# First chunk's scores from unscaled X times the norm's weights, turned half by half; query block three ahead of the second head's columns

## The chip, the cores and the metric
The kernel runs on one core of a Trainium2 chip. The metric is the device time of one execution in microseconds (us), taken as the median of several executions. One further execution of the kernel before was recorded by the hardware profiler; all rows below come from it.

## What is computed
A decoder trunk of two layers over 256 positions of width 1024, in float32. Layer 0 mixes tokens by a state-space layer (S5), layer 1 by dilated window attention. After each mixer comes the same kind of sub-layer, PEER, which decides most of the time:

```
h = rms_norm(x, norm_ffn[i])               # x * rsqrt(mean(x^2) + eps) * gain
q = h @ w_q                                # 8 heads x 2 halves x 128
s = q . sub_keys                           # 128 scores for each half
top 16 of each half; all 256 sums; top 16 of them -> 16 experts a head, 128 a token
gate = softmax(the 16 best sums)
act[e] = h . u_tab[e];   out = sum_e gate[e] * gelu(act[e]) * v_tab[e]
x = x + out
```

An expert is a row of u_tab and a row of v_tab, 8 KB together, and each token has 128 of its own in each of the two layers. These rows are read by gathers, and they are most of the kernel's bytes.

## The kernel before
**Tiles.** The 256 tokens are two chunks of 128, one token a partition. X holds both chunks, H the normed chunk in work, hT its transpose (8 tiles of 128 x 128), gains_at the norm's weights. Each chunk of each layer has its PEER step; the kernel calls the four of them phases 0 to 3. A phase has 128 gathers ("slots"), each of 128 rows of 8 KB, into a ring of 8 places (ringmem), 512 in all (L1432, GpSimd).

**A slot and a pair.** For each slot VectorE multiplies the u half by the token's H and sums (L1461). H has to be there once for each row of the quad layout: tile Hrep, written by "spreading", in which TensorE copies H by a matrix of ones and zeros in eight blocks (L508) and ScalarE copies each from PSUM to Hrep (L1018). Two slots are a pair: ScalarE makes the pair's weights from gate and gelu (L991, L1004, L1009), and TensorE adds the v halves, weighted, to the output (L495). Only then are the pair's two places of the ring free: the gather of slot s waits for the pair of slot s - 8. On each of VectorE, ScalarE and TensorE the calls `g.at(phase, n)` say where in its own stream the first n pairs of a phase are worked off. Each engine runs its stream strictly in the order written.

**The start.** Phase 0 belongs to chunk 0, and there is nothing to gather until its first experts are known. `first_layer0` on each engine runs the S5 layer of chunk 0; its last step is the GLU by halves of 512 columns (L1694 to L1698). Then, before the change: norm (`norm_halves`, L1506: sum of squares, root on ScalarE, reciprocal, H in two halves), transposes of H (`turn_halves`, L538), copies to hT (`copy_half`, L1043), and scores (`first_scores`, L739).

**The order of the first scores.** The query has 4 blocks of 512 columns, called quarters, two heads in each. In phase 0 the first quarter is chosen head by head, FIRST[0] and FIRST[1]: one head gives the experts of 16 slots. TensorE's order before is: the 32 products of the first head (L571), its scores (L748), spreading of all 8 blocks, the second head's 32 products and scores, then query blocks three and four (64 products each) whose weights lie in the ring itself, in the places of slots 4, 5 and 6, 7. `wq_used` says that such a block has been read; the gathers of slots 4 and 6 wait for it (L1428). Then pair one, the scores of blocks three and four, pair two, query block two (weights in wt), pair three, its scores.

VectorE chooses the experts (`top_k_part`, four parts; L1755 is the first instruction of one choice). Its order before: head one, the norm of chunk 1 (L1498, which overwrites H and so waits for the spreading), head two, slots 0 to 7, then quarter two, whose first part waits until all five scores of phase 0 are there. ScalarE turns each choice into row numbers and gates (`gate_quarter`, L1100; the 16 small copies are L1112, the conversion L1116 or L1121).

**The sync queue** loads the weights. After the two ring blocks (L459) it waits for the end of the second head's products (`w_used`) and loads the next block of w_glu (L443), then, once chunk 1 is normed, the next gain (L410). The rest of the weights of this stage wait for the last quarter's row numbers.

Of the kernel before, what the change touches and what calls it, by code (L numbers as in the profile page):

```python
# [30 lines left out]
ALU = mybir.AluOpType  # L31
# [3 lines left out]
P = 128  # L35
# [63 lines left out]
def build(nc, x, gains, lam, b_in, b_state, c_out, d_skip, w_glu, w_qkv, w_o, w_q, keys, experts, consts,  # L99
          masks, out):  # L100
    ctx = ExitStack()
    with ctx:
# [90 lines left out]
        turns2, whole2, fracs = [small[:, i:i + 2, :] for i in (22, 24, 26)]  # L193
        frac1, frac = fracs[:, 0, :], fracs[:, 1, :]


# [284 lines left out]
        def _(pe):  # L481
# [28 lines left out]

            def spread_first():
                pe.wait_ge(normed, norm_event(0, 0, 1) + 1)
                for u in range(2 * QUAD):
                    spread_block(0, u, u % 4, u - 4 if u >= 4 else None)
# [23 lines left out]
            def turn_halves(src, event, use):  # L538

                for half in range(2):  # L540
                    if half == 0:
                        pe.wait_ge(h_half, use + 1)
                    else:
                        pe.wait_ge(normed, event + 1)
                    for k in range(4 * half, 4 * half + 4):
                        last = pe.transpose(ps[:, 2 + half, (k % 4) * P:(k % 4 + 1) * P],
                                            src[:, k * P:(k + 1) * P], ident)
                    if half == 0:
                        last.then_inc(half_turned, 1)
                last.then_inc(turned, 1)  # L550
# [188 lines left out]
            def first_scores():  # L739
# [16 lines left out]
                pe.wait_ge(con_in, 16)  # L756
                spread_first()
                project_turned(item(0, 0, WQ0), BANKS0[0], parts=(2, 3))
                score(2, BANKS0[0], 0, (2, 3))
                pe.wait_ge(best_ready, 1)  # L760
                for i in (2, 3):
                    pe.wait_ge(wq_in[i - 2], 16)
                    project_turned(None, BANKS0[i], done=wq_used, w=wq_ring[i - 2])
                g.at(0, 1)
                score(3, BANKS0[2], 2)
                score(4, BANKS0[3], 3)
                g.at(0, 2)
                project_turned(item(0, 0, WQ0 + 1), BANKS0[1])
                g.at(0, 3)
                score(5, BANKS0[1], 1)  # L770
# [37 lines left out]

            def layer0(gphase, c):
                turn(H, norm_event(0, c, 0))  # L810
                g.at(gphase, S5_AT[0])
# [157 lines left out]
        def _(act):  # L969
# [49 lines left out]

            def spread_h():  # L1020
                for u in range(2 * QUAD):
                    copy_block(0, u, u % 4)
# [20 lines left out]
            def copy_half(half, event, use):  # L1043

                if half == 0:
                    act.wait_ge(half_turned, use + 1)
                else:
                    act.wait_ge(turned, event + 1)
                dst, src = hT[:, 4 * half:4 * half + 4, :], ps[:, 2 + half, :]
                if use == 0:  # L1050
                    last = by_parity(dst, src)
                else:
                    last = act.copy(dst.rearrange("p k t -> p (k t)"), src)
                last.then_inc((half_copied, hT_ready)[half], 1)
# [45 lines left out]
            def gate_quarter(ph, i, heads=(0, QH), apart=None):  # L1100
                e, gex = event(ph, i, heads), top_k_at(ph, i).gex
                act.wait_ge(best_ready, e)
                act.activation(gex[:, heads[0]:heads[1]], gex[:, heads[0]:heads[1]],
                               ACT.Exp).then_inc(gate_exp, 1)
                if apart:
# [82 lines left out]
            def first_layer0():  # L1188
# [38 lines left out]
                act.wait_ge(z0_ready, ST)  # L1227
                spread_h()
                gate_quarter(*FIRST[0])
                act.wait_ge(w_used, item(0, 0, WQ0) + 1)  # L1230
                copy_q(0, BANKS0[0], slice(2, 4))
                gate_quarter(*FIRST[1])
                act.wait_ge(wq_used, 1)
                act.wait_ge(score_done, 2)
                copy_q(2, BANKS0[2])
                g.at(0, 1)
                act.wait_ge(wq_used, 2)
                copy_q(3, BANKS0[3])
                g.at(0, 3)
                act.wait_ge(w_used, item(0, 0, WQ0 + 1) + 1)  # L1240
# [198 lines left out]
        def _(v):  # L1439
# [237 lines left out]
            def first_layer0():  # L1677
# [11 lines left out]
                for half in range(2):  # L1689
# [5 lines left out]
                    else:  # L1695
                        v.tensor_tensor(sig[:, BLOCK:896], sig[:, BLOCK:896], ps[:, 2, P:512], ALU.mult)
                        link(v.tensor_tensor(sig[:, 896:D], sig[:, 896:D], ps[:, 4, 0:P], ALU.mult))
                    last = v.tensor_tensor(X[:, 0, cols], X[:, 0, cols], sig[:, cols], ALU.add)  # L1698
                last.then_inc(glu_done, 1)
                v.wait_ge(glu_done, 1)  # L1700
                norm_halves(0, norm_event(0, 0, 1))
                v.wait_ge(x_in[1], 16)
                norm_sum(1)
                top_k(None, 0, *FIRST[0])

            def layer0(gphase, c):
# [20 lines left out]
                v.tensor_tensor(X[:, c, :], X[:, c, :], sig, ALU.add).then_inc(glu_done, 1)  # L1727
                v.wait_ge(glu_done, c + 1)
                norm(gphase, NORM1_AT, c, norm_event(0, c, 1), normed, None, 0)
# [191 lines left out]
            first_layer0()  # L1921
            norm_scale(1, norm_event(0, 1, 0), normed, h_spread, 2 * QUAD)
            top_k(None, 0, *FIRST[1])
            layer0(0, 1)
# [96 lines left out]
```

## Time and profile before

| | us |
|---|---|
| median of 3 runs | 1725.62 |
| lowest and highest | 1724.81, 1733.73 |
| profiled execution, own time | 1723.77 |
| its span in the trace | 1721.7 |
| TensorE, VectorE, ScalarE, GpSimd busy | 1293.6, 1096.1, 599.1, 608.9 |
| DMA, mean over the span | 397 GB/s |

A row in order of time has its start, its duration, the engine (PE is TensorE, DVE VectorE, ACT ScalarE, POOL GpSimd, SPq the sync queue), the line, the operation, output and input with their shapes, the count of merged instructions, and in brackets the idle time before it and what ended that. A table of stages gives busy time and count for each engine, the granted clock of TensorE (1.00 is 2.4 GHz, 0.50 is 1.2 GHz), the share of the 16 DMA engines and their rate. Times are counted from the start of the span.

### The profile page before, as it was taken

To read this page: it belongs to the slowest core of one execution; us is meant where nothing else is said; L and a number is where in the kernel's file an instruction comes from. 1 tells how busy PE (TensorE), PEld (TensorE's weight loads), DVE (VectorE), ACT (ScalarE), POOL (GpSimd) and SP (SyncE) were. 2 spreads that over 40 slices of the span, in tenths; PEclk is the share of its full clock that TensorE was granted. 3 is DMA by queue.
4 is the path that set the end of the run, shared out by engine and by line. 5 is a ranking of instruction groups with operands and counts; after the bars stand their busy time and mean duration, and the time that the engine had idled before them with its cause. 6 is when DMAs were issued, how large, how long until landed. Compare 5 with 4: busy or idle time off the path is not lost.

```text
span 1721.7 us, 19404 instructions
## 1 busy us (share of the span) xinstructions
PE 1293.6 (75%) x6612; PEld 552.4 (32%) x6612; DVE 1096.1 (64%) x2608; ACT 599.1 (35%) x2024; POOL 608.9 (35%) x549
## 2 busy tenths in 40 slices
PE   4986766577969868997878796799788677645554
PEld 4573211122713323333345231443253233200000
DVE  9767888744568666435447976653474848676544
ACT  5143432323243245114333332531362523234222
POOL 6014544443242234223333322322343234444441
PEclk9989878688979988997899898999898778868777
DMA  9079999999999999999999999999999999999996
GB/s 375 20 297 402 360 415 408 417 423 422 422 423 416 423 420 421 424 425 416 415 422 417 408 422 423 411 396 426 421 391 424 400 382 411 423 405 410 419 421 286
DMA packets 85923, 682.78 MB, mean 397 GB/s; under 512 B 9792, under 2 KB 10176, under 8 KB 11584
## 3 DMA queue, kind: packets, MB, share of 16 engines
q0 software_dynamic: 73728, 536.90, 75.9%
q1 hardware_dynamic: 12096, 144.64, 20.1%
q8 instruction: 52, 0.85, 0.2%
q14 instruction: 47, 0.39, 0.1%
HBM read 680.46 MB, written 1.05 MB: 396 GB/s over the span
## 4 chain that ended last, share of the span: by engine, by line
PE 37%; DMA 33%; DVE 17%; ACT 7%; issue 4%; POOL 2%; ACTq 0%; POOLq 0%; DVEq 0%
DMA ringmem<-experts,lay 23%; PE ps L495 13%; PE ps L556 12%; DMA wt<-w_qkv 9%; DVE ringmem L1461 6%; PE ps L571 5%; POOL ringmem L1432 2%; ACT lay L1112 2%; ACT S L1009 2%; PE ps L729 1%; PE ps L901 1%; PE ps L508 1%; PE ps L855 1%; PE ps L887 1%; DMA wt<-w_glu 1%
## 5 line engine op out<-in xcount | busy, mean ns | idle before, releaser
L1432 POOL DMA_INDIRECT ringmem<-experts,lay x512 | 580.3, 1133 | 1043.6 <-PE ps L495 899.3
L495 PE MATMUL ps<-ringmem,S 128*32 128x512 f32 x2048 | 620.5, 752 | 359.3 <-ACT S L1009 356.4
L1461 DVE CUSTOM_DVE_ANT_0 ringmem<-ringmem,Hrep 128x1024 f32<-128x1024 f32 x384 | 461.8, 1224 | 257.5 <-DMA ringmem<-experts,lay 255.4
L495 PEld LDWEIGHTS ps<-ringmem,S 128*32 128x32 f32 x2048 | 111.9, 125 | 755.0 <-ACT S L1009 505.0
L556 PE MATMUL ps<-wt,hT 128*128 128x512 f32 x576 | 258.2, 601 | 19.0 <-DMA wt<-w_qkv 18.9
L1004 ACT ACTIVATE gelus<-dots 128x2 f32<-128x2 f32 x224 | 45.1, 201 | 559.3 <-DVE dots L1461 553.0
L1461 DVE CUSTOM_DVE_ANT_0 ringmem<-ringmem,area 128x1024 f32<-128x1024 f32 x128 | 155.3, 1225 | 97.8 <-DMA ringmem<-experts,lay 95.5
L556 PEld LDWEIGHTS ps<-wt,hT 128*128 128x128 f32 x576 | 107.3, 191 | 171.4 <-issue 165.4
L991 ACT ACTIVATE S<-con,lay 128x32 f32<-128x32 f32 x512 | 134.6, 311 | 44.9 <-PE ps L495 44.1
L1009 ACT ACTIVATE S<-S,gelus 128x32 f32<-128x32 f32 x512 | 136.6, 314 | 24.5 <-ACT gelus L1004 1.1
L571 PEld LDWEIGHTS ps<-hT,wt 128*128 128x128 f32 x896 | 107.5, 201 | 16.1 <-issue 15.9
L571 PE MATMUL ps<-hT,wt 128*128 128x128 f32 x896 | 111.0, 286 | 0.0
L1852 DVE TENSOR_TENSOR area<-ps,con 128x512 f32<-128x512 f32 x24 | 16.6, 690 | 80.2 <-PE ps L556 68.9
L1112 ACT COPY lay<-sel 32x16 f32<-32x16 f32 (+1 forms) x288 | 57.4, 199 | 23.9 <-DVE sel L1831 20.8
L1310 ACT COPY area<-ps 128x512 f32<-128x512 f32 x12 | 7.0, 586 | 153.7 <-PE ps L556 153.7
L556 PE MATMUL ps<-wt,gT 128*128 128x512 f32 x128 | 58.6, 612 | 2.1 <-DMA wt<-w_glu 2.1
L1867 DVE CUSTOM_DVE_ANT_0 area<-ps,area 128x384 f32<-128x384 f32 (+1 forms) x32 | 24.2, 757 | 40.1 <-PE ps L855 22.4
L1461 DVE DVE_READ_ACCUMULATOR2_ANT dots<- 128x1 f32 x512 | 41.9, 82 | 0.0
L1755 DVE MAX8 qs<-ps 128x8 f32<-128x128 f32 x56 | 12.6, 284 | 45.6 <-PE ps L616 29.8
L556 PEld LDWEIGHTS ps<-wt,gT 128*128 128x128 f32 x128 | 24.4, 196 | 38.0 <-issue 34.1
L1004 ACT ACT_TABLE_LOAD x28 | 35.9, 1283 | 0.5
L901 PE MATMUL ps<-area 128*128 128x64 f32 x288 | 36.1, 271 | 0.0
(270 smaller groups left out, 1183.6 us busy)
## 6 DMA issues: line engine op xcount, KB each, us to landing
wt<-w_qkv SPq DMA_DIRECT2D x36, 2048.0 KB, 11.6
wt<-w_q SPq DMA_DIRECT2D x14, 2048.0 KB, 11.6
wt<-w_glu SPq DMA_DIRECT2D x5, 2048.0 KB, 11.7
ringmem<-experts,lay POOLq DMA_INDIRECT x512, 12.5
wt<-w_o SPq DMA_DIRECT2D x4, 2048.0 KB, 11.8
ringmem<-w_glu SPq DMA_DIRECT2D x3, 2048.0 KB, 23.7
ringmem<-w_q SPq DMA_DIRECT2D x2, 2048.0 KB, 13.4
keysT<-keys SPq DMA_DIRECT2D x2, 1024.0 KB, 23.5
```

What stands on the lines that cost most here:

```text
L495: last = pe.matmul(ps[TG * t:TG * (t + 1), half, :], S[:, u % 2, i, :], ring[:, (2 * u + i) % RING, D + half * 512:D + (half + 1) * 512], ...
L508: pe.matmul(ps[:, bank, :], rep[rows_j, :], H[rows_j, half * 512:(half + 1) * 512], start=True, stop=True, skip_group_check=True).then_inc ...
L556: last = pe.matmul(ps[:, bank, :], act[:, k, :], wt[:, n % 2, k, :], start=(k == 0), stop=(k == KT - 1))
L571: last = pe.matmul(ps[:, bank, m * P:(m + 1) * P], w[:, k, m * P:(m + 1) * P], hT[:, k, :], start=(opens and k == 0 and m == parts[0]), st ...
L901: last = pe.matmul(ps[:, 7, h * DH:(h + 1) * DH], PT[u % 2][:, j * P:(j + 1) * P], vv, start=(j == 0), stop=(j == n - 1), skip_group_check ...
L991: last = act.activation(S[:, u % 2, i, :], own, ACT.Copy, scale=lay[:, phase % NC, 1, j - 1 + i, n:n + 1])
L1004: act.activation(gelus[:, b, :], dots[:, b, :], ACT.Gelu_apprx_tanh).then_inc(gelu_ready, 1)
L1009: last = act.activation(S[:, u % 2, i, :], S[:, u % 2, i, :], ACT.Copy, scale=gelus[:, u % 2, i:i + 1])
L1112: last = act.copy(lay[TG * r:TG * (r + 1), ph % NC, :, j, n:n + width], sel[TG * j:TG * (j + 1), :, at + width * r:at + width * (r + 1)])
L1432: pool.indirect_dma_start(ring[:, s % RING, :], None, experts[phase // NC], bass.IndirectOffsetOnAxis(ap=rows[:, phase % NC, j, n:n + 1], ...
L1461: last = v.tensor_tensor_reduce(ring[:, i, 0:D], ring[:, i, 0:D], hrep(phase, j), 1.0, 0.0, ALU.mult, ALU.add, dots[:, b, second:second + 1])
L1867: v.tensor_tensor_reduce(SS[u % 2][:, 0:n], banks(2, 5)[:, at:at + n], mask[:, 0:n], 1.0, NEG, ALU.add, ALU.max, mx[:, u:u + 1]).then_inc( ...
```

## The change
Five edits, all of phase 0 of chunk 0 and of its neighbours in the streams:

1. H of chunk 0 is X times the norm's weights, without the root, written as soon as each half of X is ready. The transposes, the query and the scores are made from it. Once the root is known (`root0`), H itself is multiplied by it, before spreading; the Exp of phase 0's gates takes `root0` as its scale. The order of scores in a token doesn't depend on a positive factor.
2. The second half of the transposes has its own semaphore count and the other PSUM bank.
3. TensorE spreads four blocks, runs query block three, spreads the other four, and then does the second head. Query block four follows pair one. Pair three stands ahead of query block two.
4. VectorE works off slots 0 to 3 ahead of the second head's choice.
5. ScalarE copies four spread blocks, makes the first head's gates, copies the other four; the second head's gates follow pairs one and two and the copy of query block four.

```diff
 TensorE
-            def spread_first():
+            def spread_first(blocks):
 ...
-                    if half == 0:
-                        pe.wait_ge(h_half, use + 1)
+                    if half == 0 or use:
+                        pe.wait_ge(h_half, use + half + 1)
 ...
-                spread_first()
+                spread_first(range(QUAD))
+
+                def ring_block(i):
+                    pe.wait_ge(wq_in[i - 2], 16)
+                    project_turned(None, BANKS0[i], done=wq_used, w=wq_ring[i - 2])
+
+                ring_block(2)
+                spread_first(range(QUAD, 2 * QUAD))
                 project_turned(item(0, 0, WQ0), BANKS0[0], parts=(2, 3))
                 score(2, BANKS0[0], 0, (2, 3))
+                g.at(0, 1)
                 pe.wait_ge(best_ready, 1)
-                for i in (2, 3):
-                    pe.wait_ge(wq_in[i - 2], 16)
-                    project_turned(None, BANKS0[i], done=wq_used, w=wq_ring[i - 2])
-                g.at(0, 1)
+                ring_block(3)
+                g.at(0, 2)
                 score(3, BANKS0[2], 2)
                 score(4, BANKS0[3], 3)
-                g.at(0, 2)
+                g.at(0, 3)
                 project_turned(item(0, 0, WQ0 + 1), BANKS0[1])
-                g.at(0, 3)
                 score(5, BANKS0[1], 1)
 ...
 ScalarE
+                act.activation(gex[:, heads[0]:heads[1]], gex[:, heads[0]:heads[1]], ACT.Exp,
+                               scale=root0 if ph == 0 else 1.0).then_inc(gate_exp, 1)
 ...
-                spread_h()
+                spread_h(range(QUAD))
                 gate_quarter(*FIRST[0])
+                spread_h(range(QUAD, 2 * QUAD))
                 act.wait_ge(w_used, item(0, 0, WQ0) + 1)
                 copy_q(0, BANKS0[0], slice(2, 4))
-                gate_quarter(*FIRST[1])
-                act.wait_ge(wq_used, 1)
+                g.at(0, 1)
                 act.wait_ge(score_done, 2)
                 copy_q(2, BANKS0[2])
-                g.at(0, 1)
+                g.at(0, 2)
                 act.wait_ge(wq_used, 2)
                 copy_q(3, BANKS0[3])
+                gate_quarter(*FIRST[1])
                 g.at(0, 3)
 ...
 VectorE, first_layer0
-                    last = v.tensor_tensor(X[:, 0, cols], X[:, 0, cols], sig[:, cols], ALU.add)
-                last.then_inc(glu_done, 1)
-                v.wait_ge(glu_done, 1)
-                norm_halves(0, norm_event(0, 0, 1))
+                    v.tensor_tensor(X[:, 0, cols], X[:, 0, cols], sig[:, cols], ALU.add).then_inc(glu_done, 1)
+                    if half == 0:
+                        v.wait_ge(gain_in[1], 16)
+                    v.wait_ge(glu_done, half + 1)
+                    v.tensor_tensor(H[:, cols], X[:, 0, cols], gains_at[1][:, cols], ALU.mult).then_inc(h_half, 1)
+                e = norm_event(0, 0, 1)
+                norm_sum(0)
+                v.wait_ge(root_ready, e + 1)
+                link(v.reciprocal(root0, stat[:, 2:3]))
                 v.wait_ge(x_in[1], 16)
                 norm_sum(1)
+                v.wait_ge(turned, e + 1)
+                v.tensor_scalar(H[:, :], H[:, :], root0, None, ALU.mult).then_inc(normed, 1)
                 top_k(None, 0, *FIRST[0])
 ...
             norm_scale(1, norm_event(0, 1, 0), normed, h_spread, 2 * QUAD)
+            g.at(0, 2)
             top_k(None, 0, *FIRST[1])
             layer0(0, 1)
```

## Rows read from the trace of the kernel before

**Rows 1.** The page: span, DMA share in 40 equal slices (9 is full), the gathers' queue.
```profile
span 1721.7 us, 19404 instructions
...
DMA  9079999999999999999999999999999999999996
...
q0 software_dynamic: 73728, 536.90, 75.9%
```
**Rows 2.** Table of stages: columns are named in its first line.
```profile
core 0: us, PE busy (x) PEld busy (x) DVE busy (x) ACT busy (x) POOL busy (x), PEclk, DMA share, GB/s
...
132.00:172.00 40.00, 26.35 (x148) 13.49 (x144) 30.16 (x89) 12.68 (x40) 16.19 (x15) 0.91 0.99 401
...
146.80:181.80 35.00, 18.80 (x60) 3.83 (x60) 34.34 (x112) 14.79 (x54) 13.05 (x13) 0.81 0.95 372
...
185.03:210.00 24.97, 17.46 (x227) 7.03 (x230) 23.41 (x48) 8.35 (x37) 12.30 (x10) 0.79 0.91 362
...
300.00:500.00 200.00, 151.42 (x838) 66.22 (x836) 109.15 (x219) 62.76 (x218) 73.84 (x64) 0.85 1.01 421
```
**Rows 3.** Order of time, 87 to 99 us: start, duration, engine, line, operation, idle before.
```profile
87.31 0.69 DVE L1698 TENSOR_TENSOR X<-X,area 128x512 f32<-128x512 f32 x1
...
89.50 0.20 ACT L1037 ACTIVATE stat<-stat 128x1 f32<-128x1 f32 x1 [2.01 <-DVE stat L1510]
...
92.52 5.83 PE L571 MATMUL ps<-hT,wt 128*128 128x128 f32 x32
...
98.90 0.68 PE L748 MATMUL ps<-keysT,area 128*128 128x128 f32 x4 [0.55 <-ACT area L1222]
```
**Rows 4.** Table of stages, one stretch of 2 us (clock 0.50).
```profile
94.00:96.00 2.00, 2.00 (x11) 2.00 (x11) 0.00 (x0) 0.00 (x0) 0.00 (x0) 0.50 0.97 418
```
**Rows 5.** Order of time, 99 to 128 us: spreading, ring blocks, second head.
```profile
99.52 6.07 PE L508 MATMUL ps<-H,con 32*128 32x512 f32 x16
...
114.46 15.77 PE L571 MATMUL ps<-hT,ringmem 128*128 128x128 f32 x128
...
114.77 0.50 DVE L1755 MAX8 qs<-ps 128x8 f32<-128x128 f32 x2 [4.37 <-PE ps L748]
...
124.13 3.29 ACT L1112 COPY lay<-sel 32x8 f32<-32x8 f32 x16 [3.63 <-DVE sel L1831]
```
**Rows 6.** Order of time of GpSimd: gathers number 1, 5, 7, 13 and 15.
```profile
110.37 1.15 POOL L1432 DMA_INDIRECT ringmem<-experts,lay  x1 [37.19 <-ACT lay L1116]
...
123.35 0.94 POOL L1432 DMA_INDIRECT ringmem<-experts,lay  x1 [8.11 <-PE ps L571]
...
130.50 0.94 POOL L1432 DMA_INDIRECT ringmem<-experts,lay  x1 [4.40 <-PE ps L571]
...
145.96 0.94 POOL L1432 DMA_INDIRECT ringmem<-experts,lay  x1 [6.47 <-PE ps L495]
...
149.76 0.94 POOL L1432 DMA_INDIRECT ringmem<-experts,lay  x1 [1.62 <-PE ps L495]
```
**Rows 7.** The page, DMA issues: KB each, median us to landing.
```profile
wt<-w_qkv SPq DMA_DIRECT2D x36, 2048.0 KB, 11.6
...
ringmem<-experts,lay POOLq DMA_INDIRECT x512, 12.5
```
**Rows 8.** DMA issues between 111.5 and 112.0 us: us to landing.
```profile
wt<-w_glu SPq DMA_DIRECT2D x1, 2048.0 KB, 11.7
...
ringmem<-experts,lay POOLq DMA_INDIRECT x2, 12.1
```
**Rows 9.** Order of time, 130 to 147 us: pair one, fourth slot, block two, next quarter.
```profile
130.76 1.91 PE L495 MATMUL ps<-ringmem,S 128*32 128x512 f32 x8 [0.54 <-ACT S L1009]
...
131.35 1.22 DVE L1461 CUSTOM_DVE_ANT_0 ringmem<-ringmem,Hrep 128x1024 f32<-128x1024 f32 x1 [1.09 <-DMA ringmem<-experts,lay]
...
136.43 7.41 PE L571 MATMUL ps<-hT,wt 128*128 128x128 f32 x64
...
146.80 0.89 DVE L1755 MAX8 qs<-ps 128x8 f32<-128x128 f32 x4 [4.39 <-PE ps L748]
```

More of the change, by code:

```diff
@@ L194, in build @@
         frac1, frac = fracs[:, 0, :], fracs[:, 1, :]
+        root0 = stat[:, 4:5]
         gflat = gT[:, :, :].rearrange("p k t -> p (k t)")
@@ L509, in spread_block @@
                           start=True, stop=True, skip_group_check=True).then_inc(h_spread, 1)
-            def spread_first():
+            def spread_first(blocks):
                 pe.wait_ge(normed, norm_event(0, 0, 1) + 1)
-                for u in range(2 * QUAD):
+                for u in blocks:
                     spread_block(0, u, u % 4, u - 4 if u >= 4 else None)
@@ L545, in turn_halves @@
                     for k in range(4 * half, 4 * half + 4):
-                        last = pe.transpose(ps[:, 2 + half, (k % 4) * P:(k % 4 + 1) * P],
+                        last = pe.transpose(ps[:, 3 - half if use else 2 + half, (k % 4) * P:(k % 4 + 1) * P],
                                             src[:, k * P:(k + 1) * P], ident)
@@ L809, in layer0 @@
             def layer0(gphase, c):
+                pe.wait_ge(hrep_ready, 2 * QUAD)
                 turn(H, norm_event(0, c, 0))
@@ L1018, in copy_block, with spread_h @@
                 act.copy(hrep(phase, j)[:, half * 512:(half + 1) * 512], ps[:, bank, :]).then_inc(hrep_ready, 1)
-            def spread_h():
-                for u in range(2 * QUAD):
+            def spread_h(blocks):
+                for u in blocks:
                     copy_block(0, u, u % 4)
@@ L1048, in copy_half @@
                     act.wait_ge(turned, event + 1)
-                dst, src = hT[:, 4 * half:4 * half + 4, :], ps[:, 2 + half, :]
+                dst, src = hT[:, 4 * half:4 * half + 4, :], ps[:, 3 - half if use else 2 + half, :]
                 if use == 0:
@@ L1102, in gate_quarter @@
                 act.wait_ge(best_ready, e)
-                act.activation(gex[:, heads[0]:heads[1]], gex[:, heads[0]:heads[1]],
-                               ACT.Exp).then_inc(gate_exp, 1)
+                act.activation(gex[:, heads[0]:heads[1]], gex[:, heads[0]:heads[1]], ACT.Exp,
+                               scale=root0 if ph == 0 else 1.0).then_inc(gate_exp, 1)
                 if apart:
@@ L1727, in layer0 @@
                 v.tensor_tensor(X[:, c, :], X[:, c, :], sig, ALU.add).then_inc(glu_done, 1)
-                v.wait_ge(glu_done, c + 1)
+                v.wait_ge(glu_done, c + 2)
                 norm(gphase, NORM1_AT, c, norm_event(0, c, 1), normed, None, 0)
```

## The prediction

> **What bounds the kernel now.** I read the page first, then a table of stages, then the first 160 us in order of time. The page shows DMA as busy as it can be in nearly every slice of the 1721.7 us; only the second and third slices are not full [rows 1]. A stage in the middle (300 to 500) has a DMA share of 1.01 and 421 GB/s, and that is what "full" means here [rows 2]. Each gather moves 536.90 MB / 512 = 1.05 MB [rows 1], 2.5 us at that rate. So the end of the kernel is the start of the gathers, plus the bytes, plus every later microsecond in which DMA runs dry. The change lies between 87 and 150 us, and what counts is how many dry microseconds it adds or takes away.
>
> The order of time shows four places. (a) The first token chunk's input is finished by VectorE's addition at 87.31 + 0.69 = 88.0; then come the norm, the transposes, the first query columns (from 92.52) and their scores (98.90) [rows 3]. (b) The gathers start at 110.37, and the fifth waits until 123.35, the seventh until 130.50 [rows 6]. (c) The second head's scores are ready at 114.77, and its whole selection, up to the end of ScalarE's copies at 124.13 + 3.29 + 0.2 = 127.6, runs while the first gathers land [rows 5]; the fourth lands only at 131.35 [rows 9]. (d) At 146.80 VectorE begins the next quarter's selection, having waited 4.39 us for TensorE's last scores [rows 9]. From there it is busy 34.34 us of 35, and 23.41 of 25 in the stretch to 210, while DMA is at 0.95 and 0.91 [rows 2]. In those 63 us VectorE sets the pace, and DMA is fed by what it frees. I call 146.80 the anchor: what moves it moves the rest, as nothing behind it is independent of it.
>
> **The front, up to the first gather.** Each half of H is now one 512-wide multiplication, about 0.7 us, as the addition beside it [rows 3]. The first stands ahead of the second half's GLU, the second ahead of the sum of squares, so the sum's end moves from 89.5 to 89.5 + 1.2 = 90.7 or so. ScalarE takes the root (0.20 us) ahead of both half copies in either kernel; so although the transposes can run at 87, their copies wait for the sum. What is gained is the multiplication between root and transpose, and the transposes. Root done at 90.9, two copies of 0.6 with the projection let in after the first: 91.55 against 92.52, 1.0 us. The new full-width multiplication of H by the root goes into VectorE's idle time before the first scores at 98.90 (the sum over chunk 1, its last work there, ends near 92.5); without that cover it would cost 0.7 to 1.3 us, the duration being unseen. The Exp takes its scale from a column at no cost in sight. The clock: TensorE was at half speed at 94 to 96 (0.50) [rows 4], and the 32 products took 5.83 us where 64 take 7.41 later [rows 3, 9]. It had had nothing to do between the GLU and the transposes; now it has two short bursts in that gap. If it stays slow until the same moment, the earlier start is spent at the slow rate and half the gain goes. Bounds: 0 (all lost) to 1.0 + 2.1 (all 32 at 3.7 us). I take 0.5: first gather at 109.9.
>
> **Block three early.** After the first scores TensorE spreads four of eight blocks (half of 6.07 us at most [rows 5]), runs 64 products (half of 15.77, or 7.4 when fast [rows 5, 9]), spreads four more, then does the second head's 32 (3.7). That is about 98.4 + 0.7 + 2 + 7.4 + 2 + 3.7 = 114.2. Two things follow. Gathers five and six go out right behind the fourth, near 115 instead of 123.35; by itself this is worth nothing, since DMA was already full there (0.99 from 132 to 172 [rows 2]), and it only replaces backlog. And the sync queue's next weight block (w_glu, with the gain behind it) waits for those 32 products: 114.2 instead of 111.69. ScalarE copies the four late blocks only after the first head's gates (about 112.5 to 114.6), ahead of the third and fourth gather's landing: hidden.
>
> **The second head.** This is the costly part. VectorE now has the first four gathered slots (pairs one and two) ahead of the second head's selection. It stands idle in front of them from about 112, although the scores are ready near 116. The steps, each behind the other:
> 1. The fourth gather lands. Before: 131.35 - 110.37 = 21.0 us after the first issue [rows 6, 9], with 4.2 MB of gathers, 2.1 of w_glu and 0.5 of gain in between, which is 16.3 us at 421 GB/s and 4.7 us around it. The same load stands behind it after: 109.9 + 21.0 = 130.9. If w_glu, issued last, is served last: 10.0 + 4.7 us, 124.6.
> 2. Its dot product, 1.22 [rows 9]: 132.1.
> 3. The second head's selection, 124.13 - 114.77 = 9.3 us [rows 5]: 141.4.
> 4. The gate copies, 3.5 us [rows 5]: 144.9. They are ahead of pair three on ScalarE.
> 5. Pair three on ScalarE: before, 127.6 to 130.76 with a copy of 0.6 in it [rows 9], so 2.6 us: 147.5.
> 6. Pair three on TensorE, 1.91 us [rows 9]: 149.4. It was moved ahead of query block two, which is queued behind it.
> 7. Query block two, 64 products, 7.41 us [rows 9]: 156.8.
> 8. Its copy and scores. Before, 143.84 to 146.80 with a pair of about 1 us net between: 2.0 us, so VectorE goes on at 158.8.
>
> Against 146.80 that is **+12.0 us**. Steps 6 and 7 are at the fast clock, though TensorE waits some 9 us before them and may have fallen to half speed: then step 6 takes 1.9 more, and step 7, if its first half is slow as in rows 3 (5.83 for 32 instead of 3.7), 2.1 more. A fourth landing between the two ends of step 1 pulls the other way, so I leave the sum. Its bounds: down by 6.3 (step 1 early) and another 2.6 (front all fast), +3.1; up by 4.0 and the front's 0.5, +16.5.
>
> DMA tells the same story from its side. Gather seven waits for block four, which now stands behind pair one on TensorE: about 131 against 130.50, with 8.9 MB handed out, enough until 133, so no dry time yet. Gathers 13 and 14 need pair three: 149.5 against 145.96. Gathers 15 and 16 need pair four, which TensorE does after the last scores: about 162 against 149.76 [rows 6]. Fourteen gathers and the weights are 17.3 MB, 41 us, so DMA runs dry around 148 and again from about 153 to 162, where it was full. All later gathers follow VectorE as before.
>
> DMA's order. The weight blocks land 11.6 us after issue, in the middle of a ring of gathers that take 12.5 [rows 7]; at 421 GB/s 11.6 us are 4.9 MB, so a 2.1 MB block does not wait behind eight gathers. And w_glu, issued just before gather two, landed after 11.7, gather two after 12.1 [rows 8]: side by side. The Trainium skill, DMA: Bandwidth & Descriptors, section Queues, rings and completion order, says that each DMA engine takes turns between the queue rows that have work, a packet at a time; the trace agrees, and by that rule w_glu takes half of the rate from the gathers though it is issued behind them (130.9), while by order of issue it would be 124.6.
>
> **The sum.** Own time of the profiled execution 1723.8 (2.1 over its span), plus 12.0: 1735.8. The median of the runs shown is 1.85 above it, so **1737.6**.
>
> **Rivals.**
> - Gathers ahead of weights. The fourth gather lands at 124.6, the anchor moves by 12.0 - 6.3 = 5.7: 1731.3. For it: w_glu would be issued last, and at a slow TensorE clock later still, up to the fourth gather's end. Against it: [rows 7, 8].
> - The lateness is absorbed. If the stage from 147 to 210 has slack that the busy times hide (VectorE is busy 23.41 of 25 us in its second part [rows 2]), or DMA's dry time there shrinks by as much, only the front's 0.5 is left: 1725.1. Against it: 34.34 of 35 us busy, and a fixed order on every engine.
> - Faster. DMA decides from 147 to 210, not VectorE. Its 0.95 and 0.91, at 372 and 362 GB/s against 421 [rows 2], are 35 x 0.116 + 25 x 0.14 = 7.6 us dry. If gathers five and six, 8 us earlier, keep the ring ahead and fill this, it is -0.5 - 7.6: 1717.5. It decides only where the last scores come by 146.8, which needs steps 1 to 8 to be 12 us shorter; the lowest bound above is still 3.1 late.
> - The change misses its aim at the front: the early half turn brings nothing, as the copies wait behind the root. Half of this is in my sum; the whole would be +0.5, inside the first case.
>
> **Chances.** Forecast 0.67 (1733 to 1743), gathers first 0.13, absorbed 0.14, faster 0.06. The range takes the forecast's own, up to 1725.6 + 16.5 and a little for spread, and reaches through the first rival: 1728.5 to 1743. Half a per cent, 8.6 us, is about what can be told from no change. Slower by more than this needs an anchor at 155.4 or later: nearly all of the forecast's case, 0.66. Faster by more: 0.05. The rest, 0.29.
>
> **What would show it.** First gather at 109.4 to 110.4; root still ahead of the copies. Gathers five and six within 6 us of the first. A DVE row for the fourth slot at 124 to 132 with a long wait for DMA before it, and the second head's MAX8 behind it instead of at 114.77. The 64-product row on wt near 149 instead of 136.43, the quarter's MAX8 near 159, DMA share well under 1 between 150 and 162, and the same rows behind it shifted by one amount. I am wrong if that MAX8 stands before 150, or if it stands near 159 and the end has not moved with it.

## The result, and the profile after

The changed kernel takes 1741.41 us in the median of 8 runs (1737.46 to 1747.75), against 1726.17 for the kernel before in the same runs (1723.03 to 1733.73). The ratio is 1.0073, 95% interval 1.0055 to 1.009: **slower by 12.6 us** (9.5 to 15.5). The two medians are 15.2 us apart; that lies in the same interval, and so the size of the loss is known to some 3 us. The sum had said +12.0 and 1737.6 us; the measured median is 3.8 us above that, inside the range of 1728.5 to 1743.

The profiled execution took 1744.0 us and its span is 1742.0, 20.3 more than in the profile before. That is more than the runs differ by; the reason is in the section on the second profile of the kernel before (e9). Line numbers have moved a little: L1432 of before is L1440, L1461 is L1469, L1755 is L1770, L571 is L572, L495 is L496, L508 is L509.

Order of time of the changed kernel, the front (start, duration, engine, line, operation), which answers to [rows 3]:

```profile
86.41 0.69 DVE L1710 TENSOR_TENSOR H<-X,gain_ffn 128x512 f32<-128x512 f32 x1
...
87.15 0.66 PE L547 MATMUL ps<-con,H 128*128 128x128 f32 x4 [0.65 <-DVE H L1710]
...
90.58 0.20 ACT L1044 ACTIVATE stat<-stat 128x1 f32<-128x1 f32 x1 [3.00 <-DVE stat L1496]
90.69 1.05 ACT L1060 COPY hT<-ps 128x512 f32<-128x512 f32 x2
...
91.31 6.01 PE L572 MATMUL ps<-hT,wt 128*128 128x128 f32 x32 [0.93 <-ACT hT L1060]
...
97.87 0.68 PE L749 MATMUL ps<-keysT,area 128*128 128x128 f32 x4 [0.55 <-ACT area L1229]
```

The first half is transposed by 87.8, and the result lies there for 2.9 us until ScalarE has done the root. The projection begins 1.2 us earlier than before and takes 0.2 longer; the scores start 1.03 us earlier.

The same view, from the first gather to the anchor (gathers 1, 5, 7, 13 and 15 of [rows 6], and what answers to [rows 5] and [rows 9]):

```profile
109.36 1.15 POOL L1440 DMA_INDIRECT ringmem<-experts,lay  x1 [36.09 <-ACT lay L1123]
...
114.85 0.94 POOL L1440 DMA_INDIRECT ringmem<-experts,lay  x1 [0.30 <-issue]
...
121.64 3.63 PE L496 MATMUL ps<-ringmem,S 128*32 128x512 f32 x8 [6.39 <-ACT S L1016]
...
125.19 8.07 PE L572 MATMUL ps<-hT,ringmem 128*128 128x128 f32 x64
...
127.10 1.23 DVE L1469 CUSTOM_DVE_ANT_0 ringmem<-ringmem,Hrep 128x1024 f32<-128x1024 f32 x1 [6.38 <-DMA ringmem<-experts,lay]
...
130.81 1.23 DVE L1469 CUSTOM_DVE_ANT_0 ringmem<-ringmem,Hrep 128x1024 f32<-128x1024 f32 x1 [2.48 <-DMA ringmem<-experts,lay]
...
131.96 0.49 DVE L1770 MAX8 qs<-ps 128x8 f32<-128x128 f32 x2
...
133.54 0.94 POOL L1440 DMA_INDIRECT ringmem<-experts,lay  x1 [16.27 <-PE ps L572]
...
141.48 3.29 ACT L1119 COPY lay<-sel 32x8 f32<-32x8 f32 x16 [3.66 <-issue]
...
147.63 3.31 PE L496 MATMUL ps<-ringmem,S 128*32 128x512 f32 x8 [10.54 <-ACT S L1016]
150.88 7.41 PE L572 MATMUL ps<-hT,wt 128*128 128x128 f32 x64
151.23 0.94 POOL L1440 DMA_INDIRECT ringmem<-experts,lay  x1 [10.39 <-PE ps L496]
...
160.16 0.89 DVE L1770 MAX8 qs<-ps 128x8 f32<-128x128 f32 x4 [14.10 <-PE ps L749]
...
163.28 0.94 POOL L1440 DMA_INDIRECT ringmem<-experts,lay  x1 [9.86 <-PE ps L496]
```

The fourth slot is landed at 130.81. Only then does the second head's choice begin, at 131.96 (114.77 before); its gates are copied from 141.48, pair three runs at 147.63 after TensorE has waited 10.54 us for it, the 64 products of block two behind it at 150.88 (136.43 before), and VectorE, which waits 14.10 us, begins the next quarter at 160.16 instead of 146.80.

Table of stages of the changed kernel (time, then busy time and count of PE, PEld, DVE, ACT and POOL, granted clock, DMA share, GB/s):

```profile
150.00:163.00 13.00, 12.23 (x92) 9.39 (x88) 2.81 (x19) 4.12 (x12) 1.88 (x2) 0.98 0.54 202
...
160.00:165.00 5.00, 2.90 (x18) 1.13 (x15) 4.77 (x23) 2.44 (x9) 1.42 (x2) 1.00 0.07 10
...
100.00:163.00 63.00, 44.27 (x304) 32.72 (x300) 30.03 (x106) 25.70 (x81) 14.05 (x14) 0.84 0.72 283
100.00:223.00 123.00, 82.25 (x583) 44.99 (x581) 82.87 (x244) 45.25 (x160) 36.05 (x34) 0.75 0.78 299
```

The same two stretches of the kernel before:

```profile
100.00:163.00 63.00, 52.34 (x324) 37.55 (x320) 44.23 (x155) 25.57 (x89) 20.09 (x19) 0.89 0.83 341
100.00:223.00 123.00, 90.24 (x689) 50.33 (x687) 95.80 (x279) 49.04 (x183) 49.38 (x42) 0.83 0.88 352
```

Between 150 and 163 DMA runs at half, and from 160 to 165, until gather 15 goes out at 163.28, it does next to nothing. By 223 it has moved 123 us x 53 GB/s = 6.5 MB less than before (63 us x 58 GB/s = 3.7 MB of it by 163), and 6.5 MB at 421 GB/s [rows 2] is 15.5 us.

### The profile page after: what moved, and what is told of

Same layout as the page of the kernel before. It is cut to its first block, busy times and chain, and to the rows that moved or that the text cites. A ratio compares the mean times of both kernels' runs of the same rounds, so it can differ in the third digit from the quotient of the medians.

```text
span 1742.0 us, 19409 instructions
## 1 busy us (share of the span) xinstructions
PE 1299.8 (75%) x6612; PEld 553.9 (32%) x6612; DVE 1097.2 (63%) x2609; ACT 602.4 (35%) x2026; POOL 608.4 (35%) x549
## 3 DMA queue, kind: packets, MB, share of 16 engines
q1 hardware_dynamic: 12096, 144.64, 19.9%
## 4 chain that ended last, share of the span: by engine, by line
PE 35%; DMA 33%; DVE 18%; ACT 6%; issue 5%; POOL 3%; ACTq 0%; POOLq 0%; DVEq 0%
DMA ringmem<-experts,lay 23%; PE ps L496 13%; PE ps L557 12%; DMA wt<-w_qkv 9%; DVE ringmem L1469 6%; PE ps L572 5%; POOL ringmem L1440 3%; ACT lay L1119 2%; PE ps L509 2%; ACT S L1016 2%; PE ps L862 1%; PE ps L908 1%; DMA wt<-w_glu 1%; PE ps L894 1%; DVE area L1882 1%
## 5 line engine op out<-in xcount | busy, mean ns | idle before, releaser
L1440 POOL DMA_INDIRECT ringmem<-experts,lay x512 | 579.8, 1132 | 1063.9 <-PE ps L496 919.7
L496 PE MATMUL ps<-ringmem,S 128*32 128x512 f32 x2048 | 618.0, 752 | 361.7 <-ACT S L1016 356.4
L1469 DVE CUSTOM_DVE_ANT_0 ringmem<-ringmem,Hrep 128x1024 f32<-128x1024 f32 x384 | 461.7, 1224 | 261.4 <-DMA ringmem<-experts,lay 258.7
L496 PEld LDWEIGHTS ps<-ringmem,S 128*32 128x32 f32 x2048 | 112.2, 125 | 758.9 <-ACT S L1016 495.5
L1469 DVE CUSTOM_DVE_ANT_0 ringmem<-ringmem,area 128x1024 f32<-128x1024 f32 x128 | 155.2, 1225 | 97.6 <-DMA ringmem<-experts,lay 97.4
L572 PEld LDWEIGHTS ps<-hT,wt 128*128 128x128 f32 x896 | 105.2, 198 | 17.3 <-issue 16.0
L572 PE MATMUL ps<-hT,wt 128*128 128x128 f32 x896 | 108.7, 283 | 0.9 <-ACT hT L1060 0.9
L1770 DVE MAX8 qs<-ps 128x8 f32<-128x128 f32 x56 | 12.7, 286 | 50.8 <-PE ps L617 31.2
L1469 DVE DVE_READ_ACCUMULATOR2_ANT dots<- 128x1 f32 x512 | 42.1, 82 | 0.0
L509 PE MATMUL ps<-H,con 32*128 32x512 f32 x64 | 36.8, 755 | 0.0
```

Source lines behind the costliest of these rows:

```text
L496: last = pe.matmul(ps[TG * t:TG * (t + 1), half, :], S[:, u % 2, i, :], ring[:, (2 * u + i) % RING, D + half * 512:D + (half + 1) * 512], ...
L509: pe.matmul(ps[:, bank, :], rep[rows_j, :], H[rows_j, half * 512:(half + 1) * 512], start=True, stop=True, skip_group_check=True).then_inc ...
L572: last = pe.matmul(ps[:, bank, m * P:(m + 1) * P], w[:, k, m * P:(m + 1) * P], hT[:, k, :], start=(opens and k == 0 and m == parts[0]), st ...
L1440: pool.indirect_dma_start(ring[:, s % RING, :], None, experts[phase // NC], bass.IndirectOffsetOnAxis(ap=rows[:, phase % NC, j, n:n + 1], ...
L1469: last = v.tensor_tensor_reduce(ring[:, i, 0:D], ring[:, i, 0:D], hrep(phase, j), 1.0, 0.0, ALU.mult, ALU.add, dots[:, b, second:second + 1])
```

## The experiments

All ratios are to the kernel before, run between the others on the same chip. "Anchor" is the start of the next quarter's MAX8.

### e1: the front alone
The three orders of before are put back (TensorE's `first_scores`, ScalarE's copies and gates, no `g.at(0, 2)` on VectorE); the front of the change stays.

```diff
-                ring_block(2)
-                spread_first(range(QUAD, 2 * QUAD))
+                spread_first(range(2 * QUAD))
...
-            g.at(0, 2)
             top_k(None, 0, *FIRST[1])
```

> Kernel of the change with only its front: H without the root, turned half by half, scaled later; the orders of TensorE, ScalarE and VectorE are those of before. My theory (the front gives 1 us, the cost is all in the order): first gather at 109.4, 1.0 us earlier than before, the next quarter's MAX8 near 145.8, and the end 0 to 2 us under before, about 1725. Rival A (the unscaled H itself costs, by its extra multiplications or by the scale column of the Exp): first gather not earlier, or MAX8 later than 146.8, and a time above before by several us.

Measured: ratio 0.9985 (0.9968 to 1.0003), first gather at 110.00 in its profile, anchor at 146.07. The first gather is 0.4 us earlier than in the first profile of before and level with the second (e9: 110.02, anchor 146.15), so the full microsecond that I expected is not there. The end is 2.6 us lower with an interval of 5.5 lower to 0.5 higher. The front costs nothing, which puts rival A out; what it gives is too small to be told from no gain.

### e2: the order alone
The kernel before with the change's orders on all three engines, norm and H as before.

```diff
-                spread_first()
+                spread_first(range(QUAD))
+                ring_block(2)
+                spread_first(range(QUAD, 2 * QUAD))
...
+            g.at(0, 2)
             top_k(None, 0, *FIRST[1])
```

> Kernel before with only the change's order: block three read early, slots 0 to 3 ahead of the second head's choice, pair three ahead of query block two; norm and H as before. My theory: first gather at 110.4, MAX8 of the next quarter near 161, 14 us later than before, and the end 14 to 17 us above before, 1 us more than with the whole change. Rival A: the cost is the front's, so this kernel is within 3 us of before. Rival B (absorbed later): MAX8 near 161 but the end within 5 us of before.

Measured: ratio 1.0074 (1.005 to 1.0099), +12.8 us; anchor at 161.85 behind a wait of 15.48 us. The order carries the whole loss. The end is 12.8 above before, a little under the 14 to 17 expected, with 17 inside the interval. The anchor is 1.7 us later than in the changed kernel, and 1.4 of this is not the missing front but TensorE's clock: pair three took 3.63 us and block two's products 8.48, against 3.31 and 7.41 (granted clock 0.50 in the pair and 0.72 in the first 4 us of the products).

### e3: query block two ahead of pair three
One line of the changed kernel:

```diff
-                g.at(0, 3)
                 project_turned(item(0, 0, WQ0 + 1), BANKS0[1])
+                g.at(0, 3)
                 score(5, BANKS0[1], 1)
```

> Kernel of the change with one line moved back: query block two's 64 products stand ahead of pair three on TensorE again (its scores stay behind pair three). My theory (steps 6 and 7 stood in series behind the second head's gates): the products run from about 137 to 145, pair three still begins at 147.6, MAX8 near 152 instead of 160, and the end 8 us under the changed kernel. Rival C (the anchor is held by VectorE's own work and the landings, not by TensorE): MAX8 stays within 2 us of 160.

Order of time of e3:

```profile
137.85 4.41 PE L572 MATMUL ps<-hT,wt 128*128 128x128 f32 x38
...
143.01 3.08 PE L572 MATMUL ps<-hT,wt 128*128 128x128 f32 x26 [0.75 <-issue]
147.83 1.91 PE L496 MATMUL ps<-ringmem,S 128*32 128x512 f32 x8 [1.75 <-ACT S L1016]
149.68 1.16 PE L749 MATMUL ps<-keysT,area 128*128 128x128 f32 x8
...
150.87 0.89 DVE L1770 MAX8 qs<-ps 128x8 f32<-128x128 f32 x4 [4.60 <-PE ps L749]
```

The products now run in the time in which TensorE had waited, pair three still begins at 147.8, at the fast clock, and the anchor falls by 9.3 us to 150.87. Ratio 1.0028 (1.001 to 1.0047): 7.8 us of the 12.6 are this one line, on top of the late second head.

### e4: the weight block held back
In the changed kernel the sync queue waits for the second head's row numbers ahead of w_glu:

```diff
                     if n >= 2:
                         sp.wait_ge(w_used, n - 1)
+                    if n == 2:
+                        sp.wait_ge(idx_ready, event(0, 0))
```

> Kernel of the change in which the sync queue holds back the next block of w_glu (and the gain behind it) until the second head's row numbers are ready, so that the first gathers have the DMA engines to themselves. My theory (step 1: w_glu takes half the rate from the gathers though issued behind them): the fourth gather lands at 124 to 125 instead of 130.8, MAX8 near 153.5, 6 to 7 us under the changed kernel's 160, and the end 3 to 7 us under it. Rival D (order of issue: w_glu did not delay them): fourth landing stays near 130 and so does the end.

Order of time of e4: the fourth slot, the choice, and the wait inside it.

```profile
123.99 1.23 DVE L1471 CUSTOM_DVE_ANT_0 ringmem<-ringmem,Hrep 128x1024 f32<-128x1024 f32 x1 [1.25 <-DMA ringmem<-experts,lay]
...
125.14 0.49 DVE L1772 MAX8 qs<-ps 128x8 f32<-128x128 f32 x2
...
133.76 1.28 ACT L1112 ACT_TABLE_LOAD   x1
...
135.05 0.31 ACT L1112 ACTIVATE qs<-qs,stat 128x16 f32<-128x16 f32 x1
135.39 0.17 DVE L1846 TENSOR_REDUCE qs<-qs 128x1 f32<-128x16 f32 x1 [1.42 <-ACT qs L1112]
...
155.74 0.89 DVE L1772 MAX8 qs<-ps 128x8 f32<-128x128 f32 x4 [12.12 <-PE ps L751]
```

The landing is at 123.99, 6.8 us earlier, as the shared rate said; rival D is out. The anchor gains only 4.4 of this. 1.42 go to a wait that was hidden in the changed kernel: the second head's Exp stands on ScalarE behind the copy of query block four, and the choice ends by waiting for it. Another 1.1 are TensorE's clock: pair three took 3.63 us instead of 3.31, and the 64 products 8.16 instead of 7.41, with a granted clock of 0.80 in their first 4 us. Ratio 1.005 (1.0031 to 1.007), 4 us under the changed kernel.

### e5: second head and pair three back in place, block three early
The front, and block three between the spread blocks; everything behind the second head's scores as before. TensorE's order is then:

```diff
                 spread_first(range(QUAD))
                 ring_block(2)
                 spread_first(range(QUAD, 2 * QUAD))
                 project_turned(item(0, 0, WQ0), BANKS0[0], parts=(2, 3))
                 score(2, BANKS0[0], 0, (2, 3))
                 pe.wait_ge(best_ready, 1)
                 ring_block(3)
                 g.at(0, 1)
...
```

> Kernel of the change with its front and its early block three, but with the second head's choice, its gates and the pairs where they stood before (second head ahead of slots 0 to 3, pair three behind query block two). My theory (the moves of the second head and of pair three are the whole cost, and early gathers five and six are worth nothing, as DMA is full there): gather five near 115, the quarter's MAX8 at 145 to 146, the end 0 to 3 us under before, as with the front alone. Rival E (block three early costs by itself, by delaying the second head): MAX8 of the second head later than 116 and the anchor 3 us or more behind 146.8.

Order of time of e5:

```profile
116.09 7.31 PE L572 MATMUL ps<-hT,ringmem 128*128 128x128 f32 x64
116.36 0.50 DVE L1770 MAX8 qs<-ps 128x8 f32<-128x128 f32 x2 [4.45 <-PE ps L749]
...
132.42 3.63 PE L496 MATMUL ps<-ringmem,S 128*32 128x512 f32 x8 [9.02 <-ACT S L1016]
...
135.98 3.08 PE L749 MATMUL ps<-keysT,area 128*128 128x128 f32 x16
...
151.21 0.89 DVE L1770 MAX8 qs<-ps 128x8 f32<-128x128 f32 x4 [8.84 <-PE ps L749]
```

My expectation of 145 to 146 was wrong by 5 us. The second head comes 2.3 us later than in e1 (116.36 against 114.04), and pair one 2.4 us later (132.42 against 130.03). And with one of the two ring blocks gone from its place, TensorE is idle for 9.02 us ahead of pair one and falls to half speed (granted clock 0.50 in the pair, where it was 1.00 in the kernel before): the pair takes 3.63 us instead of 1.91 [rows 9], the two scores 3.08 instead of 2.05. These 2.4 + 1.7 + 1.0 us are the 5.1 between the anchors of e1 and e5. Rival E is right about the anchor. The end is not as late: ratio 1.0001 (0.9985 to 1.0018). Gathers 5 to 8 are out 7 to 8 us earlier than in the first profile of before and 5 to 6 earlier than in e9; whether that pays for the anchor is not shown, and DMA has still moved less than before by 223 us (see the table of all runs).

### e10: pair three ahead, the second head on time
e5 with the one line of e3 the other way round.

```diff
+                g.at(0, 3)
                 project_turned(item(0, 0, WQ0 + 1), BANKS0[1])
-                g.at(0, 3)
```

> The kernel with front and block three early, second head's choice ahead of the slots as before, in which only pair three is put ahead of query block two on TensorE, as in the change. My theory (pair three ahead is dear only when it has to wait for the second head's gates): its weights are ready near 139 to 140, pair three ends near 143, MAX8 near 153 against 151.2 without this move, so 1 to 3 us, where the same line cost 9.2 us in the changed kernel. Rival H (the line costs 9 us wherever it stands): MAX8 near 160.

Measured: anchor 150.90, against 151.21 without the move; ratio 1.0011 (0.9992 to 1.003). I had expected 153. The line that costs 9.3 us at the anchor behind a late second head costs nothing here, since pair three's weights are there when TensorE comes to it (two pairs in one go from 139.75). The dear thing is the chain of choice, gates, pair three and products, and neither edit makes it alone: with block three early in all of them, the anchor of the kernel with only the second head late (e3) stands at 150.87, with only pair three moved at 150.90, with both at 160.16.

### e8: both corrections at once
e3 and e4 together.

> Kernel of the change with both earlier corrections at once: query block two ahead of pair three, and w_glu held back until the second head's row numbers. Each alone took 9.2 and 4.4 us off the anchor (160.1 to 150.9 and 155.7). My theory: in it pair three's weights are ready near 142, block two's products run from 137 to 145, so the scores follow at about 147 and MAX8 near 148.5; the end 1 to 3 us above before. Rival F (the two overlap: once block two is ahead, the landing no longer counts): MAX8 near 151 and the end as with block two ahead alone, 5 us above before.

Measured: anchor 147.04, at the place of before and better than the 148.5 expected. But the ratio is 1.0032 (1.0014 to 1.0049), +5.5 us, where I had expected 1 to 3. The stages of e8 and, for 100 to 223 us, of the kernel before's second profile (e9) show why:

```profile
125.00:130.00 5.00, 5.00 (x38) 5.00 (x39) 4.79 (x25) 0.74 (x3) 0.00 (x0) 0.84 0.51 211
130.00:135.00 5.00, 5.00 (x37) 3.41 (x37) 3.84 (x13) 1.84 (x2) 1.31 (x2) 1.00 0.00 0
...
100.00:223.00 123.00, 86.80 (x681) 46.23 (x677) 91.52 (x267) 50.27 (x180) 47.33 (x41) 0.81 0.84 333
```
```profile
100.00:223.00 123.00, 89.76 (x683) 48.17 (x679) 94.64 (x275) 47.96 (x178) 49.38 (x42) 0.82 0.88 346
```

The first fence is e8, the second e9. VectorE begins the quarter on time, but DMA has moved 1.6 MB less than in the second profile of before and 2.3 MB less than in the first, 3.8 to 5.6 us at 421 GB/s. With six gathers out and the weights held back, DMA had nothing to do until block four was read and gather 7 went out (133.38 in its profile): its share is 0.51 from 125 to 130 and 0.00 from 130 to 135. So the anchor's place is not the whole account; DMA's dry time is.

### e6: all query blocks in one go
From e5: blocks four and two follow the second head's scores at once, pair one follows the scores of block four, and the other pairs follow the last scores. On ScalarE block three's copy goes ahead of the second head's gates.

```diff
                 ring_block(3)
-                g.at(0, 1)
                 score(3, BANKS0[2], 2)
-                score(4, BANKS0[3], 3)
-                g.at(0, 2)
                 project_turned(item(0, 0, WQ0 + 1), BANKS0[1])
-                g.at(0, 3)
+                score(4, BANKS0[3], 3)
+                g.at(0, 1)
                 score(5, BANKS0[1], 1)
+                g.at(0, 3)
```

> As the kernel before this one (front, block three early, second head's choice ahead of the slots), and besides all of query blocks three, four and two are multiplied in one go behind the second head's scores; pair one follows the fourth scores and the other pairs the fifth. My theory (before, VectorE waited 4.4 us at 142 to 147 for the last scores): fifth scores done by 137, MAX8 right behind slot 7's dot product near 142, 4 to 5 us earlier than before, and the end 3 to 6 us under before. Rival C (DMA sets the pace there): the end within 1.5 us of the front alone.

Order of time of e6:

```profile
115.48 7.31 PE L572 MATMUL ps<-hT,ringmem 128*128 128x128 f32 x64
...
123.52 7.31 PE L572 MATMUL ps<-hT,wt 128*128 128x128 f32 x64
...
133.64 1.16 PE L749 MATMUL ps<-keysT,area 128*128 128x128 f32 x8
...
141.32 1.23 DVE L1468 CUSTOM_DVE_ANT_0 ringmem<-ringmem,Hrep 128x1024 f32<-128x1024 f32 x1 [1.14 <-DMA ringmem<-experts,lay]
142.48 0.89 DVE L1769 MAX8 qs<-ps 128x8 f32<-128x128 f32 x4
```

All scores are there at 134.8, and VectorE goes from the eighth slot straight into the quarter, at 142.48, 4.3 us before the anchor of before. Ratio 0.9967 (0.9947 to 0.9987): **5.7 us faster than before** (2.2 to 9.2; the medians are 3.7 apart). The room that block three leaves is filled with work here, and TensorE runs pair one in 1.91 us again. Whether the early block three has a part in the gain is not shown: no run has the scores ahead of the pairs with block three in its old place.

### e7: and the weights behind the first gathers
e6 with the hold of e4.

> As the kernel before this one, and the sync queue holds back w_glu and the gain until the second head's row numbers are ready (near 128), so that gathers one to eight come first. My theory: slots 0 to 7 land by 134, VectorE has done them by 136, MAX8 near 136, 10 to 11 us earlier than before; the end 5 to 10 us under before, as some of it is lost where the ring is then waited for. Rival C (DMA sets the pace; moving 2.6 MB behind the gathers only changes who waits): the end no more than 1.5 us under the kernel without the hold.

Measured: anchor 141.08, not 136; ratio 0.9967 (0.995 to 0.9985), the same as e6. w_glu goes out at 129.55, before gathers seven and eight have landed, and takes its share from them: VectorE waits 4.48 us for the last of the eight, until 139.93. Rival C is right in its main point: the bytes are only moved about.

### e9: the kernel before once more
The same program with a comment added.

> The kernel before, profiled once more, to see how far its profiled execution is a typical one. Its own time in the first profile was 1723.8 while the median of 35 executions is now 1728.6, and each changed kernel trailed that profile by 2 to 5 us more than its median trails the median of before. My theory (the first profile is a quick execution, and the shifts of the start go to the end one for one): the ratio is 1 within its interval, the next quarter's MAX8 at 146.8 within 0.5 again, but gather 65 or the end 2 to 5 us later than in the first profile. Rival G (the changed kernels really give back 3 to 4 us behind gather 65): this profile repeats the first within 1 us at gather 65 and at the end.

Ratio 0.9999 (0.9978 to 1.0019); the anchor is at 146.15, 0.65 us earlier than in the first profile. Gather 65 and the last gather, in the first profile of before, in e9 and in the changed kernel:

```profile
284.35 1.54 POOL L1432 DMA_INDIRECT ringmem<-experts,lay  x1 [5.68 <-PE ps L495]
...
1696.18 0.93 POOL L1432 DMA_INDIRECT ringmem<-experts,lay  x1 [0.30 <-issue]
```
```profile
287.13 1.94 POOL L1432 DMA_INDIRECT ringmem<-experts,lay  x1 [3.05 <-PE ps L495]
...
1704.72 1.44 POOL L1432 DMA_INDIRECT ringmem<-experts,lay  x1 [0.30 <-issue]
```
```profile
299.82 1.55 POOL L1440 DMA_INDIRECT ringmem<-experts,lay  x1 [5.67 <-PE ps L496]
...
1716.09 0.94 POOL L1440 DMA_INDIRECT ringmem<-experts,lay  x1 [0.30 <-issue]
```

Two profiles of one program differ by 2.8 us at gather 65 and by 8.5 at the last. At the last gather the changed kernel is 19.9 behind the first and 11.4 behind the second; 12.6 in the runs lies between. The 20.3 us between the spans therefore hold 5 to 8 us that are no part of the change (the profiled execution of before was 2.4 us under its median, that of the changed kernel 2.6 above its own), and rival G finds no support: within these differences nothing is seen to be given back later.

### The runs side by side

| kernel | anchor | GB/s, 100 to 223 | end against before, by ratio x 1727 |
|---|---|---|---|
| before, e9 | 146.8, 146.2 | 352, 346 | 0, -0.2 |
| changed | 160.2 | 299 | +12.6 |
| e1 front alone | 146.1 | 348 | -2.6 |
| e2 order alone | 161.9 | 300 | +12.8 |
| e3 block two ahead | 150.9 | 327 | +4.8 |
| e4 weights later | 155.7 | 315 | +8.6 |
| e5 block three early | 151.2 | 329 | +0.2 |
| e10 pair three ahead | 150.9 | 332 | +1.9 |
| e8 both corrections | 147.0 | 333 | +5.5 |
| e6 scores first | 142.5 | 358 | -5.7 |
| e7 and weights later | 141.1 | 355 | -5.7 |

10 GB/s over 123 us are 1.23 MB, 2.9 us at 421. Against e9 that gives +13.7, +13.4, +5.6, +9.1, +4.1, +3.8 and -3.5 for the changed kernel, e2, e3, e4, e10, e8 and e6, and -0.6 and -2.6 for e1 and e7, each inside its interval or at its edge; against the first profile of before each is 1.8 higher. For e5 it gives +5.0, above its interval's 3.1. Gather 65 tells the same: it starts at 291.4, 291.5 and 291.4 in e3, e5 and e8, against 284.4 and 287.1 in the two profiles of before, while their ends are +4.8, +0.2 and +5.5. The intervals of the three overlap (1.7 to 8.1, -2.6 to 3.1, 2.4 to 8.5), and each profile is one execution: e5's was the slowest of its 12 runs, 8 us above their median, and e8's the quickest, 8 us below. What e5 gets back, if anything, is open.

## Why the prediction came out as it did

**The chain (steps 1 to 8) is shown.** The fourth landing was put at 130.9 and stands at 130.81; pair three's start at 147.5, at 147.63. e3 and e4 each took out one link and moved the anchor by 9.3 and 4.4 us, and e2 shows that the order carries all of it. The landing was hit with some luck: the first gather was half a microsecond earlier than forecast, and the landing came 21.45 us behind it instead of 21.0.

**The front.** I took 0.5 us, since part of the earlier start would be spent at half speed; without that it was 1.0. The profile of the changed kernel has 1.0 (109.36 against 110.37), but it is one execution. In the three profiles without the front (before, e9, e2) the first gather starts at 109.92 to 110.37, mean 110.10; in the nine with it at 109.34 to 110.69, mean 109.83. The projection does begin 1.1 to 1.4 us earlier in seven of the nine, but in e1, for one, the granted clock was 0.50 from 94 to 96 and the scores began at 98.52, against 98.90 and 98.54 in the two profiles of before. So 0.5 was a fair size, and the 1.0 of the changed kernel's own profile is more than the front gives as a rule. That the root stands ahead of the copies was right, and is why the half turn itself gives so little.

**Steps 6 and 7, the clock.** I took both fast. Pair three ran in 3.31 us, 1.4 more than the fast pair, inside the +1.9 named for it; block two's products were fast (7.41). That is all of the 1.4 us by which the anchor, at 160.16, is later than the 158.8 forecast: pair three began 0.1 later than in the sum, and the last copy and scores took 0.1 less. In e2 both steps ran partly slow (3.63 and 8.48).

**Block three early.** This step failed. Of the earlier gathers five and six I wrote that "by itself this is worth nothing", and on the move itself I put no price but the later issue of w_glu. It was costed from DMA, which was full, and not from TensorE: as one edit beside the front it moves the anchor by 5 us (e5 against e1), by delaying the second head by 2 us and by leaving TensorE idle ahead of pair one, which then ran at half speed (0.50). In the changed kernel the same shows at pair one, 3.63 us from 121.64, and so gather seven went out at 133.54 where I had 131, and ScalarE's copy of block four and the Exp behind it were late enough to matter in e4. The loss did not add to the sum there, because the choice, the gates and the landing were later still.

**From the anchor to the end.** I let the shift go through one for one. For the changed kernel this held (+13.4 at the anchor, +12.6 at the end, or 15.2 by the medians), and the case of an absorbed delay is out, as is the one of a faster kernel: the bytes missing by 223 us were not made up. As a rule it is too simple: in e8 the anchor is back and 5.5 us stay (2.4 at least). DMA's bytes by a fixed time tell more than the anchor, though e5 does not fit them. I had also put DMA's dry time around 148 and from 153 to 162; its share was 1.01 from 145 to 150, 0.67 to 0.73 from 150 to 160, and 0.07 from 160 to 165, so it ran dry later and then fully.

**DMA's order.** w_glu was issued behind the first four gathers (113.72, the fourth at 113.61) and still took its share: the fourth lands at 130.81 with it and at 123.99 without it (e4), near the 130.9 and 124.6 that stood in step 1. That the sync queue simply goes first is unlikely by [rows 8]: 2.1 MB alone at 421 GB/s are 5 us, and w_glu took 11.7. The turn-taking between queue rows, which the Trainium skill states in DMA: Bandwidth & Descriptors, Queues, rings and completion order, agrees with these times.

## What to carry to other kernels

When an engine is given a step earlier that needs a landing, follow what is queued behind that step on every engine; here one choice moved behind four slots and one pair moved ahead of one projection made a chain over four engines that neither makes alone. Work that fills an engine's wait is not free to move: taking block three out of its place left TensorE idle and slow, and the kernel became faster than before only when the place was filled again (e6). In a kernel that DMA bounds, compare bytes moved by a fixed time, and take a second profile of the kernel before when spans differ by more than the runs do.

## What the runs showed of the hardware

- After waits of 9.02 and 10.54 us TensorE ran its next 8 products in 3.63 and 3.31 us instead of 1.91, at a granted clock of 0.50 and 0.56 (e5, changed kernel); after a wait of 1.75 us they took 1.91 at 1.00 (e3).
- A block of 2.1 MB with 0.5 MB behind it, issued 0.1 us after the fourth gather, put that gather's landing off by 6.8 us, which is about its bytes at full rate (2.6 MB at 421 GB/s are 6.2).
- The full-width multiplication of H by a column, whose cost I could only bound at 0.7 to 1.3 us, took 0.74 us, about six tenths of what VectorE takes with two tensors of that width (1.28 for the norm of chunk 1, 1.23 for the dot product).
- The Exp of 128x16 whose scale is read from a column took 0.31 us, 0.22 without it (changed kernel, before): a tenth of a microsecond, where I had seen no cost.
- ScalarE's table load ended at 135.04 in e4 and its Exp began at 135.05. In the changed kernel the same load, at 133.91, was over 2.3 us before the Exp's input came, and cost nothing.
